# Two-layer hybrid encoder on 8 cores: order of the first input tiles, of group A's value projection and of the last products

### What is the reference?

```
for l in range(2):
    x = x + 1/2 * SwiGLU(RMSNorm(x))              # 1024 -> 2816 -> 1024
    h = RMSNorm(x); p = h @ W_in[l]               # columns for the head groups A, B, C
    A: 4 heads of 64, dilated windows (128,1), (512,4), (2048,16), ALiBi,
       the three branches merged by their softmax denominators
    B: 8 heads of latent attention, q and kv by RMSNorm(latent) @ W, rotary part of 32
    C: 4 heads of differential attention (two softmaxes, lambda), ALiBi, head RMSNorm
    x = x + concat(A, B, C) @ W_out[l]
    x = x + 1/2 * SwiGLU(RMSNorm(x))
out = RMSNorm(x)
```

### Which lines change?

1. Input tiles 8 to 15 are transposed one (once two) at a time between seven of the first eight products. To have eight products on half 0, the first two weight pairs are worked together: half 0 of both, then half 1 of both. The products and tiles take PSUM slots 0 to 2 in turn.
2. The value projection of group A leaves the filler of group B. It becomes a run of 128 matmuls in front of the projections of group C, evicted by ScalarE.
3. The 16 down products of the very last group become 24: half 0 as before, and half 1 by columns 0 to 511 of all eight chunks, then columns 512 to 1023. Output tiles 0 to 11 are transposed between the products, four remain behind.
4. The residue sums of pair p = 1 lie in one buffer like those of p = 0, so one copy takes the place of four. Small VectorE work (table signs, lambdas) moves.

```diff
 A_PIECES = ([("aq", r, n) for r in range(2) for n in range(4)] + [("ak", r, n) for r in range(2) for n in range(4)] +
-            [("av", 0, n) for n in range(8)])
+            [])
+def parts_of(f, g):
+    if g == 0:
+        return [(k // 2, k % 2, (0, 1), ("d", f, g, k // 2, k % 2)) for k in range(16)]
+    if f < 3:
+        return [(k % 8, k // 8, (0, 1), ("d", f, g, k % 8, k // 8)) for k in range(16)]
+    return [(k % 8, min(k // 8, 1), ((0, 1), (0,), (1,))[k // 8], ("d", f, g, k % 8, k // 8)) for k in range(24)]
+Y_AT = {**{9 + i: i for i in range(8)}, **{18 + i: 8 + i for i in range(4)}}
+def units(f, g, nfc):
+    order = []
+    if f == 0 and g == 0:
+        order = [(p, j, th) for th in range(2) for p in range(2) for j in range(2)]
+    for p in range(2 if order else 0, nfc // 2):
+        order += [(p, j, th) for j, th in ([(0, 0), (1, 0), (0, 1), (1, 1)] if g == 0 and p == 0 else
+                                           [(0, 0), (0, 1), (1, 0), (1, 1)])]
+    return order
+TILES = (1, 1, 1, 1, 1, 2, 1, 0)
...
# TensorE, ffn
+            for nu, (p, j, th) in enumerate(units(f, g, nfc)):
...
+                begin = f == 0 and g == 0 and nu < 8
+                for g_, nm in ((0, "g"), (1, "u")):
+                    key = (nm, n_, j, th)
+                    s = slot(key, i % 3 if begin else None)
+                    i += 1
...
+                    if begin and th == 0:
+                        for _ in range(TILES[2 * nu + g_]):
+                            in_tile(tile, i % 3)
+                            i += 1
+                            if tile > 8:
+                                ss_first(tile - 1)
+                            tile += 1
+                        if (nu, nm) == (3, "g"):
+                            ss_first(15)
+            for k, (dc, th, ns, key) in enumerate(parts_of(f, g)):
...
-                elif g and k >= 9:
-                    out_tile(k - 9, slot(("y", k - 9), 2 + (k - 9) % 2))
+                elif g and k in Y_AT:
+                    out_tile(Y_AT[k], slot(("y", Y_AT[k]), 2 + Y_AT[k] % 2))
...
# TensorE, project_ac
+        values("av", l, t.wA[1])
         wv = piece(l, 6, 384)
...
-    for tt in range(7, 16):
-        out_tile(tt, slot(("y", tt), (tt + 1) % 4))
+    for tt in range(12, 16):
+        out_tile(tt, slot(("y", tt), tt % 4))
# ScalarE, project_ac
+        w.wait_ge("vma", T.at("vma", l))
+        for k4 in range(4):
+            key = ("av", l, k4)
+            s, sem, v = full(key)
+            w.wait_ge(sem, v)
+            src = t.SL[s].rearrange("p (k r h e) -> p k r h e", k=4, r=2, h=2)
+            for hv in range(2):
+                ins = e.copy(t.vA[:, k4 * 4:(k4 + 1) * 4, :, hv * 128:hv * 128 + 64], src[:, :, :, hv, :])
+            ins.then_inc(*T.free(s, key))
# VectorE, residues
-            if p == 0:
-                ins = e.tensor_copy(t.resV0[nr, :].rearrange("p (i r) -> p i r", r=16)[:, :, 4 * s4:4 * s4 + 4], src)
-            else:
-                for qc in range(4):
-                    ins = e.tensor_copy(t.resV[1][qc][nr, :].rearrange("p (i r) -> p i r", r=16)[:, :, 4 * s4:4 * s4 + 4],
-                                        src[:, 32 * qc:32 * qc + 32, :])
+            ins = e.tensor_copy(t.resP[p][nr, :].rearrange("p (i r) -> p i r", r=16)[:, :, 4 * s4:4 * s4 + 4], src)
```

More of the change, by code:

```diff
@@ L257, in layout @@
     t.rmask = z(133, 128 * 2, BF16)
-    t.resV = [[z(o, 512 * 4, F32) for o in (80, 82, 84, 86)], [z(o, 512 * 4, F32) for o in (38, 136, 62, 88)]]
-    t.resV0 = z(80, S * 4, F32)
+    t.resV = [[z(o, 512 * 4, F32) for o in (80, 82, 84, 86)], [z(o, 512 * 4, F32) for o in (64, 66, 68, 70)]]
+    t.resP = [z(o, S * 4, F32) for o in (80, 64)]
     t.rden = z(16, S * 4, F32)
@@ L424 @@
 ADDED = (8, 6)
-def unit_order(first):
-    return [(0, 0), (1, 0), (0, 1), (1, 1)] if first else [(0, 0), (0, 1), (1, 0), (1, 1)]
+def units(f, g, nfc):
[7 more added lines that the diff above has]
+TILES = (1, 1, 1, 1, 1, 2, 1, 0)
 def sp_program(e, t, T):
@@ L506, in sp_program @@
             e.dma_start(out=t.dr["i_x"][c - PARK], in_=t.xT[:, c, :]).then_inc(*T.dma("xst", (l, c)))
-        for n in range(8):
-            w.wait_ge(*made(l, "av", 0, n))
+        w.wait_ge(*freed(("av", l, 3)))
         w.wait_ge("pv", T.at("pv", ("b", l, 255)))
@@ L735, in freed, with in_tile @@
         w.wait_ge("free%d" % s, T.at("free%d" % s, key))
+    def in_tile(tt, s):
+        s = slot(("x", tt), s)
+        w.wait_ge("xin%d" % (tt % 8), T.at("xin%d" % (tt % 8), tt))
+        for c in range(8):
+            ins = e.transpose(t.SL[s][:, c * 128:(c + 1) * 128], t.xin[tt % 8][:, c * 128:(c + 1) * 128], t.ident)
+        ins.then_inc(*T.up("full%d" % s, ("x", tt)))
     def transposes(lo, hi):
         for tt in range(lo, hi):
[L739 to L743, removed]
+            in_tile(tt, tt % 2)
             if tt > lo:
@@ L775, in out_tile @@
         for c in range(8):
-            freed(("d", 3, 1, c, tt // 8))
+            freed(("d", 3, 1, c, max(tt // 4 - 1, 0)))
             ins = e.transpose(t.SL[s][:, c * 128:(c + 1) * 128], t.xT[:, c, tt * 128:(tt + 1) * 128], t.ident)
@@ L784, in ffn @@
         for g, (f0, nfc) in enumerate(GROUPS):
-            for p in range(nfc // 2):
-                n_ = st["np"]
-                st["np"] += 1
+            np0, i, tile = st["np"], 0, 8
+            st["np"] += nfc // 2
+            for nu, (p, j, th) in enumerate(units(f, g, nfc)):
+                n_ = np0 + p
                 b = n_ % 2
                 w.wait_ge("wgu%d" % b, T.at("wgu%d" % b, n_))
[L790 to L806, removed]
@@ L807, in ffn @@
-            for k in range(16):
-                dc, th = (k % 8, k // 8) if g else (k // 2, k % 2)
+                begin = f == 0 and g == 0 and nu < 8
[3 more added lines that the diff above has]
+                    i += 1
+                    for c in range(8):
+                        w.wait_ge("h", T.at("h", (m, th, c)))
+                        for n in range(2):
+                            tq = th * 2 + n
+                            ins = e.matmul(t.SL[s][:, n * 512:(n + 1) * 512],
+                                           t.wgu[b][:, g_, c, j * 128:(j + 1) * 128],
+                                           t.hT[:, c, tq * 512:(tq + 1) * 512], start=(c == 0), stop=(c == 7))
+                    ins.then_inc(*T.up("full%d" % s, key))
+                    if m and g == 0 and nu == 0 and nm == "g":
+                        ss(m, 1, 2)
+                    if begin and th == 0:
[7 more added lines that the diff above has]
+                            ss_first(15)
@@ L811, in ffn @@
                 wd = t.wd1[dc] if g else t.wd[b]
-                key = ("d", f, g, dc, th)
                 s = slot(key, k % 2) if g else slot(key)
@@ L816, in ffn @@
                     freed(u)
-                    for n in range(2):
+                    for n in ns:
                         ins = e.matmul(t.SL[s][:, n * 512:(n + 1) * 512], wd[:, fcl, :],
@@ L937, in a_piece @@
         w.wait_ge("wA", T.at("wA", (l, 1)))
[L938 to L943, removed]
         wv = (t.wA[0][:, a, r * 128:(r + 1) * 128] if kind == "aq" else
@@ L1047, in project_ac, with values @@
             proj(("pj", l, "ck", 1, th), m, wv, 0, th)
+        values("cv", l, wv)
+    def values(kind, l, wv):
         for k4 in range(4):
-            key = ("cv", l, k4)
+            key = (kind, l, k4)
             s = slot(key)
@@ L1068, in group_a @@
         w.wait_ge("vma", T.at("vma", l))
-        for n in range(8):
-            evicted(l, "av", 0, n)
+        for r in range(2):
+            for n in range(4):
+                evicted(l, "ak", r, n)
+        for k4 in range(4):
+            freed(("av", l, k4))
         for nm in ("q", "k"):
@@ L1309, in ffn @@
         for g, (f0, nfc) in enumerate(GROUPS):
[L1310 to L1331, removed]
+            np0, tile = st["np"], 8
+            st["np"] += nfc // 2
+            for nu, (p, j, th) in enumerate(units(f, g, nfc)):
+                n_ = np0 + p
+                k = st["k"]
+                st["k"] += 1
+                T.slot[("use", k)] = ("u", n_, j, th)
+                if k >= 2:
+                    freed(T.slot[("use", k - 2)])
+                key = ("g", n_, j, th)
+                s, nm, v = full(key)
+                w.wait_ge(nm, v)
+                e.activation(t.sg[k % 2], t.SL[s], AF.Silu).then_inc(*T.free(s, key))
+                if k < 4:
+                    n = TILES[2 * k] + TILES[2 * k + 1]
+                    load(tile, tile + n)
+                    tile += n
+                if k == 3:
+                    scale(0, 1)
+                if k == 6:
+                    w.wait_ge("lam", T.at("lam", ("t2_", 1)))
+                    for l_ in range(DEPTH):
+                        for nm in ("t1_", "t2_"):
+                            e.activation(cs(t, nm + str(l_)), cs(t, nm + str(l_)), AF.Exp).then_inc(
```

(40 more changed lines are left out.)

### What does the profiler show before the change?

One profiled execution on the slowest core, in us unless ns is written; L12 is line 12 of the kernel. 1 busy time (PEld: TensorE's weight loads), 2 busy tenths in 40 slices (PEclk: granted clock), 3 DMA queues, 4 the chain that ended last, 5 costly groups with the idle time before them and its releaser, 6 DMA issues.

```text
span 3437.0 us, 60622 instructions; the slowest of 8 cores (3425.5 to 3437.0 us)
## 1 busy us (share of the span) xinstructions
PE 3307.1 (96%) x24302; PEld 1642.9 (48%) x24624; DVE 1178.7 (34%) x1602; ACT 1559.9 (45%) x1712; POOL 266.7 (8%) x330
## 2 busy tenths in 40 slices
PE   5999999999999999999999999999998999999998
PEld 3444444656445444444444444456663444444444
DVE  3452537432342262121341212643216223512114
ACT  5110125999589941101121011489958997210112
POOL 0000012000100000001000001100001010000010
PEclk7999999999999999999999999999999999999999
DMA  6344546001342302343514324520122431042342
GB/s 145 53 72 51 79 48 114 2 2 24 69 122 63 57 1 27 37 48 39 54 15 49 34 39 51 103 23 2 20 42 73 115 69 18 13 51 24 45 52 99
DMA packets 289073, 175.69 MB, mean 51 GB/s; under 512 B 158432, under 2 KB 271584, under 8 KB 285408
## 3 DMA queue, kind: packets, MB, share of 16 engines
q0 software_dynamic: 238048, 108.15, 24.9%
q1 hardware_dynamic: 50752, 63.64, 6.1%
HBM read 223.47 MB, written 30.47 MB: 74 GB/s over the span
## 4 chain that ended last, share of the span: by engine, by line
PE 81%; ACT 10%; DVE 3%; issue 3%; DMA 1%; SPq 0%; ACTq 0%; another core or an unknown queue 0%; DVEq 0%; POOL 0%; POOLq 0%
PE ps L801 35%; PE ps L818 17%; ACT arena L1402 7%; PE ps L1149 7%; PE ps L838 3%; PE ps L1007 3%; PE ps L1200 3%; PE ps L1164 3%; PE ps L1221 2%; PE ps L1027 2%; DVE arena L1596 1%; PE ps L1054 1%; ACT arena L1443 1%; PE ps L1112 1%; DMA arena<-i_dist 1%
## 5 line engine op out<-in xcount | busy, mean ns | idle before, releaser
L801 PE MATMUL ps<-arena 128*128 128x512 bf16 x5517 | 1221.3, 381 | 18.4 <-DVE arena L1596 12.4
L801 PEld LDWEIGHTS ps<-arena 128*128 128x128 bf16 x5632 | 550.7, 98 | 686.8 <-issue 27.6
L1331 ACT ACTIVATE arena<-ps 128x1024 f32<-128x1024 f32 x176 | 180.1, 1023 | 1334.9 <-PE ps L801 1334.9
L818 PE MATMUL ps<-arena 128*128 128x512 bf16 x2760 | 607.3, 379 | 3.0
L1402 ACT ACTIVATE arena<-ps 128x1024 bf16<-128x1024 f32 x512 | 499.7, 1021 | 25.2 <-PE ps L1007 8.4
L1666 DVE TENSOR_TENSOR arena<-arena,ps 128x1024 bf16<-128x1024 f32 x176 | 214.6, 1221 | 840.4 <-PE ps L801 840.3
L1443 ACT ACTIVATE arena<-ps 128x1024 bf16<-128x1024 f32 x528 | 490.2, 1085 | 26.0 <-PE ps L1095 13.0
L818 PEld LDWEIGHTS ps<-arena 128*128 128x128 bf16 x2816 | 275.5, 98 | 330.9
L1149 PE MATMUL ps<-arena 128*128 128x512 f16 x1024 | 310.0, 385 | 6.6 <-DVE arena L1878 2.7
L1007 PE MATMUL ps<-arena 128*128 128x512 bf16 x971 | 292.5, 378 | 18.0 <-ACT arena L1402 8.7
L1680 DVE SCALAR_TENSOR_TENSOR arena<-ps,arena 128x1024 f32<-128x1024 f32 x128 | 156.7, 1224 | 369.9 <-PE ps L818 369.6
(11 more groups left out here) (157 smaller groups left out, 2297.7 us busy)
## 6 DMA issues: line engine op xcount, KB each, us to landing
arena<-ffn_w_gate POOLq DMA_DIRECT2D x44, 512.0 KB, 8.7
arena<-ffn_w_up POOLq DMA_DIRECT2D x44, 512.0 KB, 11.4
arena<-i_dist POOLq DMA_DIRECT2D x34, 512.0 KB, 5.1
arena<-ffn_w_down POOLq DMA_DIRECT2D x32, 384.0 KB, 7.1
i_x<-arena SPq DMA_DIRECT2D x12, 1024.0 KB, 14.0
arena<-i_x SPq DMA_DIRECT2D x12, 1024.0 KB, 16.2
arena<-ffn_w_down POOLq DMA_DIRECT2D x32, 320.0 KB, 13.4
i_dist<-arena SPq DMA_DIRECT2D x68, 128.0 KB, 1.8
```

What stands on the lines that cost most here:

```text
L801: ins = e.matmul(t.SL[s][:, n * 512:(n + 1) * 512], t.wgu[b][:, g_, c, j * 128:(j + 1) * 128], t.hT[:, c, tq * 512:(tq + 1) * 512], start= ...
L818: ins = e.matmul(t.SL[s][:, n * 512:(n + 1) * 512], wd[:, fcl, :], t.aT[:, fcl, th * 1024 + n * 512:th * 1024 + (n + 1) * 512], start=(fcl ...
L1331: e.activation(t.sg[k % 2], t.SL[s], AF.Silu).then_inc(*T.free(s, key))
```

### How fast was the old version?

| | |
|---|---|
| time, median of 3 | 3438.97 us (3438.27 to 3441.89) |
| profiled execution | 3438.59 us, span of its slowest core 3437.0 us |
| spans of the cores | 3425.5 to 3437.0 us |
| granted TensorE clock, mean | 0.985 to 0.988 |
| busy, share of the span | PE 96%, PEld 48%, DVE 34%, ACT 45%, POOL 8% |
| chain of waits by engine | PE 81%, ACT 10%, DVE 3%, issue 3%, DMA 1% |

### Did it help?

About level: a run takes 0.16% less time than it did.

The changed kernel took 3434.89 us against 3442.06 us for the kernel before in the same series of alternating runs; the ratio is 0.9984, 95% interval 0.9976 to 0.9992, so 0.16% or 5.5 us less. (Times are medians of all executions, and some, here and in the experiments, took 3560 to 3990 us with the cores of a die at a lower granted clock; every ratio leaves those out, and without them the two medians are 3433.8 and 3439.6 us.) The profiled execution has a slowest span of 3431.2 us against 3437.0 before; the median of the eight cores falls from 3431.2 to 3422.4 us. That profiled execution was the quickest of the changed kernel's ten behind the ratio by this measure: their median cores took 3422.4 to 3429.2 us, 3425.6 in the middle.

What follows compares the result with a forecast made beforehand. TensorE waiting at the start, TensorE and ScalarE both nearly full in group B, TensorE alone in the projections, VectorE at the end. Sum -9 + 28 - 14 - 4 - 4, given as -3 to -5: 3434 us, range 3420 to 3448.

Steps and rivals of the forecast that it cites:

- One reading: Start of the kernel: TensorE's second product of the first weight pair was read as starting at 47.85 us.
- The start: Start: tile work hides between eight products; nine products done near 101 us instead of about 110, -9 us.
- The values: Group A's value projection, 128 matmuls before group C's projections: fully exposed at 13.99 us in each of two layers, +28 us.
- What group B gives back: Group B: returns only what ScalarE allows, 7 us of some 260 a layer, -14 us.
- the case in which TensorE alone sets the pace: Group B: if TensorE is the limit, the values cost nothing net; about 3422 us; no separate chance given.
- the other, in which nothing comes back: Group B: strongest rival, ScalarE is the real limit and nothing comes back; about 3449 us; no separate chance given.
- The residue copies: Residue copies: fewer pieces save about 2 us a layer, -4 us.
- The end: End: four tiles instead of nine behind the products, but five transposes ahead of the last product, about -4 us.

### Why was the prediction right in its range and which step was mis-sized?

The prediction gave 3434 us (3420 to 3448); the change took 3434.89 us, 0.16% less than before. It favoured a gain of over 0.2% by a little (0.42 to 0.36), and the measured gain lies just within 0.2%. That the middle of the range lies within 1 us of the time is partly luck: its terms add up to -3 us, which was stretched to "-3 to -5" without a further term, and the misses of the terms below have both signs. (One reading was off, without effect: at 47.85 us in the kernel before, the first product makes its last two matmuls; it is not yet the second.)

**The main cause.** Three gains and one loss nearly cancel, and the loss is the move of group A's value projection out of group B. With that move alone left out, the kernel took 3420.81 us (ratio to before 0.9946, 0.9929 to 0.9962), where the whole change gives 0.9984 (0.9976 to 0.9992). The other parts gain 0.54%, 18.6 us (the new start alone 10.7 of them), and the move takes 0.38%, 13 us, of it away. The traces show where 9.7 us of these 13 arise: group B became 18.1 us shorter and the projections behind it 27.8 longer. Where the other 3 us arise is not shown. The profiled execution of the changed kernel was the quickest of the ten behind its ratio (median core 3422.4 us; the ten lie at 3422.4 to 3429.2), so its trace need not hold them.

**The start** was forecast at -9 us, by counting products done when the second token half gets to full speed (nine near 101 us instead of near 110). The changed kernel has them just after 99.7 us, the first down products begin 10.2 us earlier, and with this part alone the kernel took 3428.85 us, 0.9969 of before, 10.7 us less. The forecast named no later cost, and there was none: the weight pair that is freed later than before is not waited for in the chain.

**The values** were forecast at +28 us for the run of 128 matmuls in two layers. It measured 13.9 us a layer, +27.8. The price was taken from the same shape in group C, 13.99 us, where TensorE is the only engine near full, as it is in the new stage (56.04 of 57.50 us).

**What group B gives back** is the step that was mis-sized: 7 us a layer were forecast and 9.0 measured (264.5 to 255.5 us). It was judged from a stretch in which ScalarE idled 1.4 of 42 us; the whole group idles more. The better row is that of all 512 exponentials: 25.2 us idle before, 12.4 after, and 4.8 us less busy because they overlap more, 17.6 us in two layers, close to the 18.1 that group B lost. The reason why not all 14 us come back was right: ScalarE comes next. In the chain of waits over group B of layer 1 it has 39% in the changed kernel, TensorE's work about half, VectorE 2%. With another 112 matmuls of 512 columns a layer left out of group B (24 us of TensorE), group B shrank by 2.4 us only, from 255.5 to 253.1, and in both layers together TensorE sat idle 34.0 us before its score matmuls instead of 8.2. So the case in which TensorE alone sets the pace and the move costs nothing (forecast at 3422 us) is excluded, and so is the other, in which nothing comes back (3449 us): before the change group B was held by both engines in turn, and without 14 us of TensorE's work it runs within 2.4 us of the length to which the thinned kernel brought it. That the 9 us came from TensorE's matmuls and not from VectorE's evictions of the values, which left group B with them, no run shows by itself; VectorE's 2% of the chain speaks against it.

The Trainium skill, "ScalarE: Activation LUTs", section "What ACT_TABLE_LOAD costs", gives 186 ns + 0.833 ns an element for an activation with immediate scale and bias, and some 93 ns of overlap with the next. By that page, as an estimate, 256 exponentials of 1024 columns take 242 us at least. The kernel thinned by those 112 matmuls has ScalarE busy with them for 246 us in each layer's group B (492.5 in two), which agrees within 2%. One exponential takes 1021 to 1023 ns on average in the traces, where the page's figure gives 1039, and overlapping ones mostly start 920 or 992 ns apart, where it gives 946; the measured ones decide.

**The residue copies**, one in the place of four, were forecast at -4 us, a guess from their number. Group A became 1.8 and 2.8 us shorter. With the 32 small copies put back it took 81.2 and 80.6 us again (before 80.5 and 81.6; changed 78.7 and 78.8), with the values alone put back it stayed short (79.5 and 78.8), and with the new start alone, small copies and all, it was long (80.7 and 81.0). So it is the copies and not the move of the values that shortened it. In the time of the whole kernel this part does not stand out: 3434.68 us in the one execution with the small copies put back.

**The end** was forecast at -4 us: fewer tiles behind the last product, but their transposes ahead of it. The stretch up to the last product grew by 5.3 us and the rest shrank by 9.2, -3.9 in all. No run isolated this part. But the kernel without the move of the values (0.9946) and the one with the new start alone (0.9969) differ in the end and in the residue copies only: 7.9 us, where the two were forecast at 8. Their traces put -3.7 us on the end and -3.4 on group A. What remains behind the last product is a chain for the first of four tiles and then VectorE's rhythm of 1.53 us a tile.

The differences between the stages sum to -8.7 us, and the median core of the profiled executions moved by -8.8, but the time by only 5.5. The reason is for the most part that the profiled execution of the changed kernel was a quick one. The median core of its ten executions took 3425.6 us, and of nine of the kernel before, run beside the experiments, 3430.6: this is -5.0. The cores also lie further apart with the whole change: from slowest to fastest 7.8 to 18.9 us (16.3 in the middle), where the nine of before have 11.0 to 18.0 (12.7) and the three with the values left in group B 10.1 to 13.9. As far as three executions show, the wider spread goes with the move of the values; how it arises was not tested. Group C varies most between cores, from 246.6 to 251.8 us in layer 1 of the changed kernel and from 245.9 to 250.7 before.

### What carries over to other kernels?

Filler work in a stage that two engines fill about equally is cheap, not free and not dear: moving it out returns only the part up to the next engine's floor (here 9 of 14 us), while where it lands it may cost its full length. Before moving such work, compare the bounding engine's idle and overlap over the whole stage with the length of the run at its new place. And when several parts go in together, time the kernel without each: here the total of -5.5 us hid one part of +13. A single profiled execution can mislead about such sums by 3 us, so set its length beside those of the others.

### What did the runs show of the hardware beyond the expected?

Exponentials on ScalarE became cheaper in busy time when their inputs were always ready: 512 of them took 499.7 us (before), 494.9 (changed) and 492.5 (thinned filler) at an unchanged 1021 to 1023 ns each, because successive ones overlap: without overlap 512 of 1021 ns would fill 523 us, and of the 511 pairs 322, 416 and 448 overlapped. ScalarE's busy share thus understates how much room there is: it was 40.62 of 42 us with 42 exponentials in the stretch and 41.17 of 42 with 44.

TensorE's mean granted clock was 0.985 to 0.991 on all eight cores in the profiled executions before and after the change. At a granted clock of 1.00, which is 2.4 GHz, 48 matmuls of 512 columns took 10.36 us (at 544 us of the changed kernel), 215.8 ns each. The Trainium skill, "TensorE: Matmul & The Clock Gate", section "Wait — 56ns, not 53.3ns?", gives 215.7 ns from start to start for this shape, and the trace agrees. Over the first 18 us of group A in layer 1 the granted clock differed from core to core, from 0.62 to 0.91 before and from 0.62 to 1.00 in the changed kernel; with such a spread a difference of 2 us a layer is only seen over all cores.
